# Leaving the tokens' inverse roots out of the columns behind six borders of a ten-stage transformer kernel

**Profile.** How to read it: one execution, slowest core, us unless ns; L and a number is a source line. 1 busy time by engine, 2 the same in 40 slices (tenths; PEclk the granted TensorE clock), 3 DMA queues, 4 the chain that set the end, 5 groups by cost and what they waited for, 6 DMA issues and landing times.

```text
span 1935.4 us, 27107 instructions
## 1 busy us (share of the span) xinstructions
PE 1838.6 (95%) x11546; PEld 1607.8 (83%) x11546; DVE 1088.8 (56%) x1474; ACT 918.5 (47%) x1350; POOL 255.0 (13%) x207
## 2 busy tenths in 40 slices
PE   5999999999899999999999999899999999989998
PEld 5888899997678887888799999587888887748887
DVE  4677585543466656665674554546655342456564
ACT  5556565351455555555574352455554234125442
POOL 0000026431000000000014542100000022210000
PEclk9999999999999999999999999999999999699999
DMA  9564443323536554665343323426565531026551
GB/s 323 187 205 141 144 153 88 88 74 117 191 95 218 183 190 155 226 203 182 105 153 109 109 67 120 152 79 225 186 195 164 164 109 66 1 77 202 186 189 65
DMA packets 210816, 284.87 MB, mean 147 GB/s; under 512 B 7896, under 2 KB 186249, under 8 KB 210569
## 3 DMA queue, kind: packets, MB, share of 16 engines
q1 hardware_dynamic: 210697, 283.15, 45.7%
HBM read 282.09 MB, written 1.05 MB: 146 GB/s over the span
## 4 chain that ended last, share of the span: by engine, by line
PE 80%; DVE 8%; ACT 5%; issue 3%; POOL 2%; DMA 1%; SPq 1%; POOLq 0%; DVEq 0%; ACTq 0%
PE psum L932 18%; PE psum L479 10%; PE psum L480 10%; PE psum L481 10%; PE psum L934 8%; PE psum L1381 3%; PE psum L1311 3%; PE psum L1327 3%; DVE weights_lo L431 2%; PE psum L1416 2%; PE psum L563 1%; PE psum L1316 1%; DVE arena L1994 1%; PE psum L931 1%; ACT weights_hi L424 1%
## 5 line engine op out<-in xcount | busy, mean ns | idle before, releaser
L932 PE MATMUL psum<-x_hi_lo,weights_hi 128*128 128x512 f32 x1504 | 526.9, 399 | 3.8 <-DVE arena L1056 3.6
L431 DVE TENSOR_TENSOR weights_lo<-weight_ring,weights_hi 128x2048 fp32r<-128x2048 f32 x192 | 434.2, 2289 | 158.5 <-ACT weights_hi L424 158.4
L424 ACT CAST weights_hi<-weight_ring 128x2048 fp32r<-128x2048 f32 x192 | 359.7, 1906 | 28.9 <-DVE xnT L2132 10.3
L934 PE MATMUL psum<-x_hi_lo,weights_lo 128*128 128x256 f32 x1316 | 369.9, 281 | 0.0
L932 PEld LDWEIGHTS psum<-x_hi_lo,weights_hi 128*128 128x128 f32 x1504 | 274.5, 189 | 57.5 <-DVE weights_lo L431 4.0
L934 PEld LDWEIGHTS psum<-x_hi_lo,weights_lo 128*128 128x128 f32 x1316 | 249.2, 189 | 7.5
L938 ACT COPY arena<-psum 128x256 f32<-128x256 f32 x188 | 69.2, 372 | 288.2 <-PE psum L932 287.6
L479 PE MATMUL psum<-weights_hi,h_hi_lo 128*128 128x512 f32 x480 | 187.9, 391 | 1.7 <-DVE h_hi_lo L2975 1.1
L481 PE MATMUL psum<-weights_hi,h_hi_lo 128*128 128x512 f32 x480 | 186.8, 389 | 0.0
L480 PE MATMUL psum<-weights_lo,h_hi_lo 128*128 128x512 f32 x480 | 186.8, 389 | 0.0
L480 PE MATMUL psum<-weights_lo,x_hi_lo 128*128 128x256 f32 (+1 forms) x544 | 164.1, 302 | 0.0
(11 more groups left out here) (475 smaller groups left out, 3467.1 us busy)
## 6 DMA issues: line engine op xcount, KB each, us to landing
weight_ring<-in_ffn_gate SPq DMA_DIRECT2D x44, 1024.0 KB, 5.5
weight_ring<-in_ffn_up SPq DMA_DIRECT2D x44, 1024.0 KB, 5.5
weight_ring<-in_ffn_down SPq DMA_DIRECT2D x44, 1024.0 KB, 5.0
weight_ring<-in_w_in SPq DMA_DIRECT2D x44, 1024.0 KB, 5.8
weight_ring<-in_mlp_w SPq DMA_DIRECT2D x32, 1024.0 KB, 5.4
weight_ring<-in_w_out SPq DMA_DIRECT2D x12, 1024.0 KB, 5.0
weight_ring<-in_xattn_k SPq DMA_DIRECT2D x8, 1024.0 KB, 5.5
weight_ring<-in_xattn_v SPq DMA_DIRECT2D x8, 1024.0 KB, 5.2
```

What stands on the lines that cost most here:

```text
L424: e.op.copy(hi_of(key), ring_t[:, slot_of(key), :]).then_inc(hi_cut.step(key), 1)
L431: e.op.tensor_tensor(w_lo[:, slot_of(key), :], ring_t[:, slot_of(key), :], hi_of(key).bitcast(F32), SUB).then_inc(lo_cut.step(key), 1)
L932: m = T.matmul(psum[:, b, :], part(0, k), flat(x_hl[:, k]), start=k == 0, stop=k == KD - 1)
L934: T.matmul(psum[:, b, 256:512], part(1, k), x_hl[:, k, 0, :], start=False, stop=False)
```

**Timings so far.**

| what | before |
|---|---|
| median of 3 runs | 1938.74 us (1938.51 to 1939.43) |
| profiled execution, its own time | 1937.69 us |
| its span in the trace | 1935.4 us |
| mean granted TensorE clock | 0.979 |
| busy: PE / weight loads | 1838.6 us (95%) / 1607.8 us (83%) |
| busy: VectorE / ScalarE / GpSimd | 1088.8 us (56%) / 918.5 us (47%) / 255.0 us (13%) |
| chain that ended last, by engine | PE 80%, DVE 8%, ACT 5%, issue 3%, POOL 2% |

**Computes.**

```python
def rms_norm(x, w):
    return x * lax.rsqrt(jnp.mean(x * x, axis=-1, keepdims=True) + EPS) * w

for l in range(DEPTH):                      # DEPTH is 2
    h = swiglu(rms_norm(x, norm_pre[l, 0]), ffn1_gate[l], ffn1_up[l], ffn1_down[l])
    x = x + 0.5 * rms_norm(h, norm_post[l, 0])
    h = parallel_head_groups(rms_norm(x, norm_pre[l, 1]), ...)          # mixer
    x = x + rms_norm(h, norm_post[l, 1])
    h = memory_cross_attention(rms_norm(x, norm_pre[l, 2]), ...)        # softmax((u @ wq) @ k / 16) @ v @ wo
    x = x + rms_norm(h, norm_post[l, 2])
    h = swiglu(rms_norm(x, norm_pre[l, 3]), ffn2_gate[l], ffn2_up[l], ffn2_down[l])
    x = x + 0.5 * rms_norm(h, norm_post[l, 3])
...                                                                     # mixer2
h = rms_norm_2(x, norm_mlp_pre)
x = x + rms_norm_2(jnp.square(jax.nn.relu(h @ mlp_w1)) @ mlp_w2, norm_mlp_post)

def swiglu(u, w_gate, w_up, w_down):
    return (silu(u @ w_gate) * (u @ w_up)) @ w_down
```

**Change tried.** The six borders are those behind mixer, cross (both layers), ffn2 of layer 0 and mixer2. There the turn waits for the gained x and no longer for the scaled one: squares, mean and root of x come later in each engine's order, and the multiplication by the root (596) is not done. As the columns then lack a factor for each token, cross puts the root into the scale and the bias of its exponentials; a feed-forward stage puts it into the Silu of its first group, multiplies the gates of the other groups by a token factor that TensorE spreads over the partitions, and makes the floor of its closing norm from the mean of squares; mlp scales its Relu and multiplies its other hidden values by the factor before they are squared. In all borders the turn of tile 1 is moved from the start of the second product of tile 0 to its middle; where the old stage ends in out_last, the six borders' turn of tile 0 moves from the middle of the last slab's product to its start.

```diff
+        FACTOR_LEFT = [(n, l) for l in range(DEPTH) for n in ("mixer", "cross")] + [("ffn2", 0), ("mixer2", 0)]
+        token_root = lambda t, n=1: inv_rms[:, 2 + t:2 + t + n]
 ...
         def turn_tensor(e, r, t, split_too):
-                e.wait_ge(*rows_scaled.at(r, t, g))
+                e.wait_ge(*(out_added.at(r, t, "scaled", g) if r in FACTOR_LEFT else rows_scaled.at(r, t, g)))
 ...
         def residual_scalar(e, r, t, done, following, clear=()):
-            if following is not None:
+            if r in FACTOR_LEFT:
+                if t:
+                    squares_scalar(e, r, 0)
+                kept_scalar(e, r, t, following)
+                if t:
+                    squares_scalar(e, r, 1)
+            elif following is not None:
                 squares_scalar(e, r, t)
                 scaled_scalar(e, r, t)
                 kept_scalar(e, r, t, following)
 ...
         def sum_vector(e, r, t, gain, following):
-            V.scalar_tensor_tensor(inv_rms[:, t:t + 1], ssq[:, 2 * t:2 * t + 1], D * EPS, ssq[:, 2 * t + 1:2 * t + 2], ADD, ADD).then_inc(out_added.step(r, t, "mean"), 1)
+            floor = out_floor[:, t:t + 1] if r[0][:3] == "ffn" and before_of(r) in FACTOR_LEFT else D * EPS
+            V.scalar_tensor_tensor(inv_rms[:, t:t + 1], ssq[:, 2 * t:2 * t + 1], floor, ssq[:, 2 * t + 1:2 * t + 2], ADD, ADD).then_inc(out_added.step(r, t, "mean"), 1)
             for n in range(2):
                 V.scalar_tensor_tensor(x[:, t, half(n)], stage_scratch[:, t, half(n)], inv_rms[:, t:t + 1], x[:, t, half(n)], MUL, ADD).then_inc(out_added.step(r, t, "sum", n), 1)
-            if following is not None:
+                if r in FACTOR_LEFT:
+                    weighed_vector(e, r, t, n)
+            if following is not None and r not in FACTOR_LEFT:
                 scaled_vector(e, r, t)
 
+        def weighed_vector(e, r, t, n):
+            e.wait_ge(pre_landed, pre_n.get(r, 0))
+            e.wait_ge(*(out_added.at(r, t, "sum", n) if r != START else (x_landed[t], 16)))
+            e.op.scalar_tensor_tensor(stage_scratch[:, t, half(n)], x[:, t, half(n)], ROOT_D, pre_w[:, half(n)], MUL, MUL).then_inc(out_added.step(r, t, "scaled", n), 1)
+
+        def floor_vector(e, r, t):
+            mean_vector(e, r, t)
+            e.wait_ge(*columns_made.at(r, t, "mean"))
+            e.op.tensor_scalar(out_floor[:, t:t + 1], token_root(t), D * EPS, None, MUL).then_inc(columns_made.step(r, t, "floor"), 1)
 ...
         def residual_vector(e, r, gain, following, clear=()):
             sum_vector(e, r, 1, gain, following)
+            if r in FACTOR_LEFT:
+                floor_vector(e, r, 0)
             if following is not None:
                 keep_vector(e, r, 1, following)
+            if r in FACTOR_LEFT:
+                floor_vector(e, r, 1)
 ...
         def out_last(e, r, slabs, product, split_too, seen=0):
+                    if t and last and r in FACTOR_LEFT:
+                        turn()
+                    out_tile(e, key, lhs, t, product, False, last, turn if t and last and r not in FACTOR_LEFT else None)
 ...
-        def rows_product(e, key, b, o, t, ready):
+        def rows_product(e, key, b, o, t, ready, between=None):
             for k in range(KD):
+                if k == KD // 2 and between:
+                    between()
 ...
+        def factor_tensor(e, r, product, moved):
+            b, clear = banks.take((r, "factor"), WORK4, [moved.at(r, "factor")])
+            for t in range(NT):
+                e.wait_ge(*root_taken.at(before_of(r), t))
+                m = e.op.matmul(psum[:, b, P * t:P * t + P], token_root(t).to_broadcast([P, P]), ident, start=True, stop=True)
+            m.then_inc(product.step(r, "factor"), 1)
+
+        def factor_scalar(e, r, product, moved):
+            e.wait_ge(*product.at(r, "factor"))
+            e.op.copy(token_factor, psum[:, banks.of.get((r, "factor"), 4), 0:TOK]).then_inc(moved.step(r, "factor"), 1)
 ...
         def ffn_vector(e, r, following, late=False):
+                    if before_of(r) in FACTOR_LEFT:
+                        halves_sum(V, silu[:, j, :], banks.of.get((r, "gate", i, j), 4)).then_inc(ffn_hidden.step(r, "gate sum", i, j), 1)
+                        e.wait_ge(*ffn_hidden.at(r, "gate sum", i, j))
+                        e.wait_ge(*ffn_gated.at(r, "factor"))
+                        V.tensor_tensor(silu[:, j, :], silu[:, j, :], token_factor, MUL).then_inc(ffn_hidden.step(r, "gate", i, j), 1)
 ...
         def cross_vector(e, l):
+            V.tensor_scalar(cross_scale[:, :], token_root(0, 2), c_scale, None, MUL).then_inc(cross_weighed.step(r, "scale"), 1)
-                    V.tensor_scalar(top[:, h], top[:, h], -c_scale, None, MUL).then_inc(cross_weighed.step(r, "top", h), 1)
+                    V.scalar_tensor_tensor(top[:, h], top[:, h], -c_scale, token_root(0, 2), MUL, MUL).then_inc(cross_weighed.step(r, "top", h), 1)
 ...
         def mlp_vector(e):
+                    V.tensor_tensor(hv[:, j], hv[:, j], token_factor, MUL).then_inc(ffn_hidden.step(MLP_, "scaled", i, j), 1)
```

More of the change, by code:

```diff
@@ L206, in build @@
         minus_half = sb("minus_half", [P, 16])
+        out_floor, cross_scale = sb("out_floor", [P, 2]), sb("cross_scale", [P, 2])
         posi = sb("posi", [P, TOK], I32)
+        token_factor = posi[:, :].bitcast(F32)
         lg, alog, dtb = sb("lg", [P, 16]), sb("alog", [P, 16]), sb("dtb", [P, 16])
@@ L588, in squares_scalar @@
                     e.wait_ge(*out_added.at(r, t, "sum", n))
-                    e.wait_ge(*out_squared.at(r, t, n))
+                    e.wait_ge(*out_squared.at(r, 1 if r in FACTOR_LEFT else t, n))
+                    if r in FACTOR_LEFT and t:
+                        e.wait_ge(*rows_scaled.at(r, 0, "squares", n))
                 e.op.activation(unread[:, n, :], x[:, t, half(n)], ACT.Square, accum_out=ssq[:, 4 + 2 * t + n:5 + 2 * t + n]).then_inc(rows_scaled.step(r, t, "squares", n), 1)
@@ L621, in sum_vector, with mean_vector @@
                 V.scalar_tensor_tensor(x[:, t, half(n)], stage_scratch[:, t, half(n)], inv_rms[:, t:t + 1], x[:, t, half(n)], MUL, ADD).then_inc(out_added.step(r, t, "sum", n), 1)
-            if following is not None:
+                if r in FACTOR_LEFT:
+                    weighed_vector(e, r, t, n)
+            if following is not None and r not in FACTOR_LEFT:
                 scaled_vector(e, r, t)
+        def weighed_vector(e, r, t, n):
+            e.wait_ge(pre_landed, pre_n.get(r, 0))
+            e.wait_ge(*(out_added.at(r, t, "sum", n) if r != START else (x_landed[t], 16)))
+            e.op.scalar_tensor_tensor(stage_scratch[:, t, half(n)], x[:, t, half(n)], ROOT_D, pre_w[:, half(n)], MUL, MUL).then_inc(out_added.step(r, t, "scaled", n), 1)
+        def mean_vector(e, r, t):
+            e.wait_ge(*rows_scaled.at(r, t, "squares", 1))
+            e.op.scalar_tensor_tensor(token_root(t), ssq[:, 4 + 2 * t:5 + 2 * t], D * EPS, ssq[:, 5 + 2 * t:6 + 2 * t], ADD, ADD).then_inc(columns_made.step(r, t, "mean"), 1)
         def scaled_vector(e, r, t):
-            V = e.op
-            e.wait_ge(pre_landed, pre_n.get(r, 0))
             for n in range(2):
-                e.wait_ge(*(out_added.at(r, t, "sum", n) if r != START else (x_landed[t], 16)))
-                V.scalar_tensor_tensor(stage_scratch[:, t, half(n)], x[:, t, half(n)], ROOT_D, pre_w[:, half(n)], MUL, MUL).then_inc(out_added.step(r, t, "scaled", n), 1)
+                weighed_vector(e, r, t, n)
                 if n == 0:
-                    e.wait_ge(*rows_scaled.at(r, t, "squares", 1))
-                    V.scalar_tensor_tensor(inv_rms[:, 2 + t:3 + t], ssq[:, 4 + 2 * t:5 + 2 * t], D * EPS, ssq[:, 5 + 2 * t:6 + 2 * t], ADD, ADD).then_inc(columns_made.step(r, t, "mean"), 1)
+                    mean_vector(e, r, t)
+        def floor_vector(e, r, t):
+            mean_vector(e, r, t)
+            e.wait_ge(*columns_made.at(r, t, "mean"))
+            e.op.tensor_scalar(out_floor[:, t:t + 1], token_root(t), D * EPS, None, MUL).then_inc(columns_made.step(r, t, "floor"), 1)
         def keep_vector(e, r, t, following):
@@ L659, in residual_pool @@
                 e.op.tensor_tensor(inv_rms[:, t:t + 1], inv_rms[:, t:t + 1], minus_half[:, 0:1], ALU.pow).then_inc(root_taken.step(r, t, "out"), 1)
-                if following is not None:
+                if following is not None and r not in FACTOR_LEFT:
+                    scaled_pool(e, r, t)
+            if r in FACTOR_LEFT:
+                for t in range(NT):
                     scaled_pool(e, r, t)
         def scaled_pool(e, r, t):
-            e.wait_ge(*columns_made.at(r, t, "mean"))
+            e.wait_ge(*columns_made.at(r, t, "floor" if r in FACTOR_LEFT else "mean"))
             e.op.tensor_tensor(inv_rms[:, 2 + t:3 + t], inv_rms[:, 2 + t:3 + t], minus_half[:, 0:1], ALU.pow).then_inc(root_taken.step(r, t), 1)
@@ L885, in out_last @@
         def out_last(e, r, slabs, product, split_too, seen=0):
```

(51 more changed lines are left out.)

**Forecast.** TensorE was taken to bound the kernel, stopping at borders. Six borders gain 27 us, the later turn at unchanged borders 3, the factor's matmuls cost 4: 26 us, giving 1913 us, between 1904 and 1925 us.

**Outcome.** Faster: a run takes 1.0% less time than it did.

| what | before | after |
|---|---|---|
| median | 1939.09 us (1938.51 to 1939.48, 4 runs) | 1919.44 us (1916.91 to 1920.87, 4 runs) |
| ratio to before | 1 | 0.9898, 95% interval 0.988 to 0.9915 |
| profiled execution, its own time / span | 1937.69 / 1935.4 us | 1920.87 / 1919.1 us |
| mean granted TensorE clock | 0.979 | 0.980 |
| VectorE busy | 1088.8 us (56%) | 1123.7 us (59%) |

The account below looks back on a forecast made before the run.

Parts of the forecast that it names:

- the chain of squares, mean, root and scaling could leave the border: At the changed borders the turn waits only for the gained x, there about 2.6 us sooner; tile 0 keeps a stop.
- tile 1's stop would go: At the mixer to cross border, tile 1's turn comes half a product later, its operand sooner: its 2.24 us go.
- about 4.5 us for each of six borders: Gain at the six changed borders from shorter stops and about 0.8 us of slow matmuls behind tile 1's: 27 us.
- The token factor's matmuls, about 1 us in each of four stages: Cost on TensorE of making the token factor, set against the gain: about 1 us in each of four stages.
- The 3 us for the later turn at unchanged borders: Gain of some 3 us from the later turn at the borders otherwise unchanged.
- the 88 multiplications hide behind TensorE: VectorE, busy 56% and a group ahead, should hide 88 multiplications of at most 422 ns, 37 us in all.
- the rival that they do not (about 1950 us): The multiplications stand in the path from gate to hidden, stopping TensorE each time: 37 us added; slower was given 0.06.

**Why the prediction was right in sum and wrong in two of its terms.**

The forecast was 1913 us, between 1904 and 1925; the kernel takes 1919.44 us. It is faster, as forecast, by 19.7 us where 26 us were counted. The main cause of the gain is that TensorE stops less at the borders for the chain of squares, mean, root and scaling: in the profile the waits in front of the turns fall from 43.8 to 22.2 us, and with the stops go stretches at the lower clock behind them. Both halves of the change act on these stops: with the later turn of tile 1 alone, and all roots where they were, the ratio to the kernel before was 0.9919, with the roots left out alone 0.9899, and with both 0.9898. The traces, cut by stage, show what each term came to (16.3 us in all, the difference of the two profiled spans):

| stages (what is changed at their opening border) | counted | measured in the profile |
|---|---|---|
| two cross stages (roots left out, turn later) | 9 us | 6.36 + 5.82 = 12.2 us |
| three feed-forward stages (the same, and the factor) | 13.5 less 3 for the factor | -1.82 - 2.58 - 0.76 = -5.2 us |
| mlp (the same) | 4.5 less 1 | 3.6 us |
| first ffn1 and two mixer stages (turn later only) | 3 us | 0.99 + 3.45 + 3.21 = 7.7 us |
| mixer2 (nothing) | 0 | -2.0 us |

That the sum came so close is in part luck: the feed-forward stages fell 15.7 us short of what was counted and mixer2 2.0 us, while the cross stages and the unchanged borders gave 7.8 us more. Differences of a us in one stage are not clear of noise: the first ffn1 took between 206.0 and 207.8 us in the profiles of kernels that are alike in it.

- That the chain of squares, mean, root and scaling could leave the border, and that tile 1's stop would go: right. At the border from mixer to cross of layer 1 the stop before tile 1's turn went from 2.24 us to none and that before tile 0's from 2.80 to 0.22 and 0.73 us. The cross stages gained 6.36 and 5.82 us, above the 4.5 us counted; the granted clock of the first went from 0.95 to 1.00.
- The step that failed is "about 4.5 us for each of six borders". It priced the border and did not ask where TensorE would stop next. In the three feed-forward stages TensorE comes sooner to the place where the first hidden values must be out of their accumulator bank, and these wait in program order behind three cuts of weights and a table load on ScalarE and three cuts on VectorE, none of which became faster. In ffn2 of layer 0 TensorE is there 5.0 us sooner and the bank is free only 1.2 us sooner. TensorE stops for 3.7 us in each of the three (before: 1.11 us in one of them), and its granted clock is 0.52 for the next 6.2 us in ffn2 of layer 0. With the factor's matmuls moved to a bank that was free earlier, which moves the banks of the products behind them too, the ratio to the kernel before went from 0.9898 to 0.9846, and the three stages became 16.7 us shorter in the profile. They then gain 11.5 us against the kernel before, where 10.5 us were counted with the factor's cost: without the new stop the price holds. The 0.5% by which the ratio fell (10 us) is more than the 6 us by which the sum was missed.
- The price was that of one border, mixer to cross, taken for all six, though the trace before has them apart: TensorE stood 5.0 us in front of the turns at each mixer to cross border, 3.2 us at each cross to ffn2 border, 2.2 us from ffn2 to ffn1 and 7.2 us from mixer2 to mlp. Together that is 25.9 us, less than the 27 us counted. That a border can give more than its stops is seen in the two cross stages: their stops in front of the turns fell by 8.2 us, and they gained 12.2 us at a clock that was granted at 1.00 instead of 0.95 and 0.98.
- "The token factor's matmuls, about 1 us in each of four stages" was right for their own time (1.22 us in one stage) and wrong for what stands before them: they took, in the rotation of four banks, the very bank that tile 0's row products had just filled. The factor did not bring this wait into the kernel: with the later turn alone, and no factor, the next product takes that bank and waits 2.54 us for it in each of the three stages.
- The 3 us for the later turn at unchanged borders were too little: 7.7 us. The stop shrinks only by 1.4 us at each of the two mixer borders (2.24 to 0.81 us in layer 0), but the stretch at half clock behind it goes too: the granted clock of both mixer stages rises from 0.98 to 0.99. The windows of 3.44 us behind this stop in layer 0, before and after (the granted clock, third from the end, is 0.55 and 1.00):

```profile
221.46:224.90 3.44, 3.44 (x18) 3.44 (x19) 1.50 (x3) 2.58 (x5) 0.17 (x2) 0.55 0.02 5
...
220.48:223.92 3.44, 3.44 (x28) 3.24 (x29) 1.51 (x3) 3.28 (x5) 0.17 (x2) 1.00 0.03 5
```

- The two parts do not add up. Stage by stage the reason is seen: in the cross stages they do add in part (10.6, 6.2 and 12.2 us), in the two mixer stages it is the later turn that works (6.7 us with both, 1.6 us with the roots alone), and in the feed-forward stages whichever part brings TensorE sooner makes the stop for the hidden values longer (none or 1.1 us before, 2.5 us with the turn alone, 2.2 with the roots alone, 3.7 with both), so that the three stages gain 0.9, 0.7 and lose 5.2 us.
- That the 88 multiplications hide behind TensorE, and the rival that they do not (about 1950 us): the forecast was right. Without them the ratio was 0.9908, against 0.9898 with them: no faster.

What stays open: mixer2, which no part changes, takes between 229.4 and 237.4 us in the six profiles, at granted clocks of 0.93 to 0.90. One execution of each kernel was profiled, so it is not shown whether this goes with the kernel or with the execution; it was not followed up. Whether a shorter path to the hidden values (their Silu and their product ahead of the cuts, on both engines) would do the same as the other bank was not tried, nor which half of the change the other bank pays for.

**What to carry to other kernels.**

When a wait is taken off the engine that bounds the kernel, follow that engine forward to the next thing it waits for, and look at when that is made by the other engines, whose programs have not become shorter: here TensorE came 5.0 us sooner to a bank that was free 1.2 us sooner. A new use of a rotating buffer is placed where its turn falls: look up which buffer that is and what frees it. And time each half of a change by itself: here one call moved by half a product was worth 0.8%, the roots left out alone 1.0%, and both together no more than that; only when the next stop was removed did the time fall further (0.9846).

**What the runs showed of the hardware that was not expected.**

A stop of TensorE can cost more than its length. Behind the 3.72 us stop in ffn2 of layer 0 the clock was granted at 0.52 for 6.2 us, and matmuls of 128x256 took 0.41 us where they took 0.28; taking three such stops, 11.2 us together, away shortened their stages by 16.7 us. With only the turn of tile 1 moved, its stop in cross of layer 0 was 0.81 instead of 2.24 us, that of tile 0 still 2.80 us, and the stage's granted clock 1.00 instead of 0.95: 1.4 us less of stops, 3.4 us less of time. The size of the effect varies, and the length of the stop alone does not tell it: cross of layer 1 had the same stops before and 0.98, and in ffn2 of layer 0 the 6.2 us behind a stop of 2.54 us (later turn alone) were granted at 1.00, those behind one of 2.22 us (roots alone) at 0.72.
